# First loads reordered, norm weights loaded to all rows, and more idle products on TensorE

**Profile.** How to read it: one execution, slowest core, us unless ns; L and a number is a source line. 1 busy time by engine, 2 the same in 40 slices (tenths; PEclk the granted TensorE clock), 3 DMA queues, 4 the chain that set the end, 5 groups by cost and what they waited for, 6 DMA issues and landing times.

```text
span 1297.5 us, 21249 instructions
## 1 busy us (share of the span) xinstructions
PE 1252.0 (96%) x8627; PEld 709.1 (55%) x8627; DVE 579.4 (45%) x1120; ACT 293.2 (23%) x524; POOL 14.2 (1%) x38
## 2 busy tenths in 40 slices
PE   9999999999999999999999999999999999999996
PEld 8999999999983343334433333333333333343332
DVE  5898999986955232322322222232222222232231
ACT  5444444445641010111101110011001010011011
POOL 1000000000000000000000000000000000000000
PEclk9999999999999999999999999999999999999999
DMA  9553453355799999999999999999999999999995
GB/s 356 196 189 136 165 182 139 139 187 207 266 407 423 427 430 429 433 429 431 430 429 432 429 432 432 432 431 431 433 429 432 433 432 431 430 433 425 427 429 223
DMA packets 29097, 467.47 MB, mean 360 GB/s; under 512 B 4442, under 2 KB 5386, under 8 KB 6652
## 3 DMA queue, kind: packets, MB, share of 16 engines
q1 hardware_dynamic: 29051, 466.82, 86.2%
HBM read 465.17 MB, written 1.64 MB: 360 GB/s over the span
## 4 chain that ended last, share of the span: by engine, by line
PE 66%; DMA 31%; DVE 2%; issue 0%; ACT 0%; DVEq 0%; SPq 0%; POOL 0%; POOLq 0%
PE pb L914 19%; PE pb L646 18%; PE pb L941 10%; DMA work<-in_w_gate_up 9%; DMA split_w<-in_w_gate_up 7%; DMA work<-in_w_down 4%; DMA late_w<-in_w_down 4%; DMA split_w<-in_w_down 4%; PE pb L971 3%; DMA late_w<-in_w_gate_up 2%; PE pb L864 2%; PE pb L807 2%; PE pb L587 1%; PE pb L733 1%; PE pb L735 1%; PE pb L734 1%
## 5 line engine op out<-in xcount | busy, mean ns | idle before, releaser
L1811 DVE TENSOR_SCALAR work<-pb 64x512 f32<-64x512 f32 x64 | 43.7, 683 | 522.0 <-PE pb L921 520.9
L914 PE MATMUL pb<-work,ubuf 128*64 128x512 f32 x1024 | 230.9, 604 | 14.2 <-DMA work<-in_w_gate_up 14.2
L646 PE MATMUL pb<-parts,whi 128*128 128x272 f32 (+1 forms) x1248 | 204.1, 285 | 0.0
L646 PEld LDWEIGHTS pb<-parts,whi 128*128 128x128 f32 x1248 | 172.4, 188 | 2.8 <-issue 2.8
L914 PEld LDWEIGHTS pb<-work,ubuf 128*64 128x64 f32 x1024 | 74.8, 139 | 158.2 <-issue 145.4
L1333 DVE TENSOR_TENSOR wlo<-work,whi 128x1024 fp32r<-128x1024 f32 x104 | 126.5, 1223 | 31.0 <-ACT whi L1074 30.2
L1074 ACT ACTIVATE whi<-work 128x1024 fp32r<-128x1024 f32 x104 | 109.9, 1061 | 107.2 <-PE pb L646 84.4
L914 PE MATMUL pb<-split_w,ubuf 128*64 128x512 f32 x544 | 119.9, 593 | 6.6 <-DMA split_w<-in_w_gate_up 6.6
L646 PE MATMUL pb<-parts,wlo 128*128 128x272 f32 (+1 forms) x624 | 126.1, 283 | 0.0
L941 PE MATMUL pb<-work,ubuf 128*64 128x512 f32 x544 | 123.6, 596 | 0.7 <-DMA work<-in_w_down 0.2
L914 PE MATMUL pb<-late_w,ubuf 128*64 128x512 f32 x480 | 107.5, 601 | 8.0 <-DMA late_w<-in_w_gate_up 8.0
(11 more groups left out here) (272 smaller groups left out, 1232.4 us busy)
## 6 DMA issues: line engine op xcount, KB each, us to landing
work<-in_w_gate_up SPq DMA_DIRECT2D x27, 4096.0 KB, 29.7
late_w<-in_w_gate_up SPq DMA_DIRECT2D x14, 4096.0 KB, 30.5
work<-in_w_down SPq DMA_DIRECT2D x13, 4096.0 KB, 29.0
split_w<-in_w_gate_up SPq DMA_DIRECT2D x13, 4096.0 KB, 30.8
work<-in_w_in SPq DMA_DIRECT2D x39, 1024.0 KB, 4.8
late_w<-in_w_down SPq DMA_DIRECT2D x6, 4096.0 KB, 27.3
split_w<-in_w_down SPq DMA_DIRECT2D x6, 4096.0 KB, 29.1
work<-in_w_gate_up SPq DMA_DIRECT2D x10, 2048.0 KB, 20.9
```

The costliest lines, as they stand in the source:

```text
L646: ins = pe.matmul(pb[:, bank + j, 0:TALL - t0], w[:, x, k * UNIT + j * P:k * UNIT + (j + 1) * P], of, start=first and w is whi and of is x ...
L914: ins = pe.matmul(pb[u * SLOTS:(u + 1) * SLOTS, bank, :], xT[:, 2 * i + k, :], w[:, k, u * HID:(u + 1) * HID], start=(i == 0 and k == 0), ...
L1811: dve.tensor_scalar(hg, pb[0:SLOTS, 4 + s, :], LIMIT, None, ALU.min).then_inc(min_rdy, 1)
```

**Old kernel.**

- median of 3 executions: 1299.15 us
- lowest and highest: 1297.8 and 1300.94 us
- span of the profiled execution: 1297.5 us
- PE busy: 1252.0 us (96%)
- DVE, ACT, POOL busy: 579.4, 293.2, 14.2 us
- DMA: 467.47 MB, mean 360 GB/s
- the chain that ended last: PE 66%, DMA 31%, DVE 2%

**Reference program.**

```python
def rmsnorm(x, w):
    x32 = x.astype(jnp.float32)
    y = x32 * lax.rsqrt(jnp.mean(x32 * x32, axis=-1, keepdims=True) + EPS)
    return (y * w.astype(jnp.float32)).astype(x.dtype)
...
def token_mixer(h, w_in, dw_w, dw_b, ln_w, ln_b, w_conv_out, b_conv_out, gn_w, w_ret_out, w_mix_out):
    Bsz, L, _ = h.shape
    z = h @ w_in
...
    a, b = jnp.split(z_conv, 2, axis=-1)
    u = a * jax.nn.sigmoid(b)
    u = causal_depthwise_conv(u, dw_w, dw_b)
...
    meta = jnp.broadcast_to(meta_tokens[None].astype(x.dtype), (Bsz, N_META, x.shape[-1]))
    h = jnp.concatenate([meta, x], axis=1)
    for layer in range(DEPTH):
        h = h + token_mixer(rmsnorm(h, norm_mix_w[layer]), w_in[layer], conv_dw_w[layer],
...
        h = h + moe_ffn(rmsnorm(h, norm_ffn_w[layer]), w_router[layer], b_router[layer],
                        w_gate_up[layer], b_gate_up[layer], w_down[layer], b_down[layer])
    out = rmsnorm(h, norm_final_w)
```

**Change tried.** The tokens are issued first, then the norm weights as one load that repeats the row for all 128 partitions in SBUF, then the meta tokens, both halves of the first weight unit, and the parameters. The two spreading products and their semaphore are gone; VectorE waits for the load and reads the weights in SBUF. The idle products were 3 and 4 around the spreading products; they are 14 in one run, 2 after each of the three turned tiles and 3 after the parameters.

```diff
-        wrow = [dflat[32 * c:32 * c + 1, 4 * D:4 * D + 512] for c in range(2)]
-        wmb = pb[:, 2:4, :].rearrange("p a b -> p (a b)")
+        wmb = dflat[:, 4 * D:5 * D]
...
-            for c in range(2):
-                sp.dma_start(wrow[c], a["norm_mix_w"][0:1, c * 512:(c + 1) * 512]).then_inc(wmb_in, 16)
             xr = a["x"][0].rearrange("(t p) n -> p t n", p=P)
             for t in range(TT):
                 sp.dma_start(hx[:, t, :], xr[:, t, :]).then_inc(x_in[t], 16)
+            sp.dma_start(wmb, a["norm_mix_w"][0:1, :].to_broadcast([P, D])).then_inc(wmb_in, 16)
             sp.dma_start(hm[0:META, :], a["meta_tokens"]).then_inc(meta_in, 16)
...
             half_unit(0, begun)
+            half_unit(1, landed[place(0)[0]])
             rows = {0: a["conv_dw_w"][0].rearrange("w (c p) -> (w c) p", p=P)}
...
-            half_unit(1, landed[place(0)[0]])
...
             pe.wait_ge(masked, 2)
-            keep_busy(3, 0)
-            pe.wait_ge(wmb_in, 16 * 2)
-            for c in range(2):
-                ins = pe.matmul(pb[:, 2 + c, :], ones[32 * c:32 * c + 1, :], wrow[c], start=True, stop=True)
-            ins.then_inc(wmb_done, 1)
-            keep_busy(4, 0)
+            keep_busy(14, 0)
             for t in (0, 1, 2):
                 pe.wait_ge(xn_done, t + 1)
...
                 ins.then_inc(cols, 1)
+                keep_busy(2, 0)
             pe.wait_ge(par_in, 16 * 8)
             for r, n in enumerate((P, P, NPAR - 2 * P)):
                 copyT(pb[:, 3, r * P:r * P + n], prow[0:n, r, :], n).then_inc(cols, 1)
+            keep_busy(3, 0)
             pe.wait_ge(colse, 3)
...
-            dve.wait_ge(wmb_done, 1)
+            dve.wait_ge(wmb_in, 16)
```

More of the change, by code:

```diff
@@ L233, in build_block @@
         x_in, meta_in, wmb_in = [sem(f"x_in{t}") for t in range(TT)], sem("meta_in"), sem("wmb_in")
-        begun, wmb_done = sem("begun"), sem("wmb_done")
+        begun = sem("begun")
         eid_in, par_in, bias_in, tab_in, rout_in, nwb_in = (sem(n) for n in ("eid_in", "par_in", "bias_in", "tab_in", "rout_in", "nwb_in"))
```

**Outcome.** About level: a run takes 0.21% more time than it did.

| | before | changed |
|---|---|---|
| median | 1299.15 us (11 runs, 1297.8 to 1301.62) | 1301.01 us (11 runs, 1298.25 to 1305.58) |
| ratio to before | | 1.0021, 95% interval 1.0011 to 1.0031 |
| span of the profiled execution | 1297.5 us | 1300.3 us |
| PE busy | 1252.0 us | 1251.8 us |
| second projection begins (chain) | 21.95 us | 23.25 us |

The changed kernel is slower by 1.9 us between the medians where 2.6 us less were forecast (the ratio says 0.21%, which is 2.7 us, and its interval of 0.11 to 0.31% is clear of no change). The busy time of no engine tells it; the head does. First the chain of waits of the changed kernel, start, duration and what; it answers to the earlier trace rows.

The account below looks back on a forecast made before the run. The first 14 us were taken as bound by the tokens' load, then TensorE; transposes 1.2 us sooner plus 1.8 us from first products made 3.0 us, 2.6 us counted, giving 1296.5 us, range 1293 to 1301.

Parts of the forecast that it names:

- The norm weights land near 7.2 us: Head loads: the 512 KB norm load adds about 1.5 us, eating the earlier tokens' 0.7 us; no gain and no loss.
- TensorE's rate doubles on the way: TensorE in the head: 14 idle products in one run double its rate; transposes end about 1.2 us sooner, seven idle products included.
- The first products save 1.8 us: First projection: its first 24 products, 3.6 us at the slow rate, save 1.8 us at the doubled rate.
- The rest of the kernel only shifts: Everything behind the first 14 us: moves with the head, with no gain or loss of its own.
- The way to the other side: TensorE slow through transposes: seven idle products cost 3.7 us, first run ends 0.9 us late; 1302 us; slower had chance 0.19.

**Why the prediction was wrong.**

**The main cause** is the load of the norm weights. Filling 128 rows it moves 512 KB, and VectorE, which waits for it with its first scaling, starts at 8.92 us where it started at 7.34. With the loads alone changed and about as many idle products as before, the kernel took 1300.49 us against 1299.14 (ratio 1.0011, interval 1.0002 to 1.002), and the second projection, the first work behind the head, began at 23.14 us against 21.95. With the idle products alone it took 1299.59 us, which isn't clear of no change, and the second projection began at 20.66 us, 2.59 us sooner than in the changed kernel (23.25 us). The forecast had counted on the idle products, through TensorE's rate, for its whole gain, and in the time they gave none: the nine that stand between and behind the transposes took 3.02 us of the changed kernel's path, more than the faster transposes saved (5.53 us down to 3.94).

**The norm weights land near 7.2 us, just ahead of the old start of the scaling at 7.34, so no gain and no loss: this step failed.** It took the bytes up to this load and divided them by the DMA rate, as if loads were finished one after the other. The load landed at 8.9 us. With the load made from 128 different rows it still landed at 8.2 us, when 2.13 MB had moved and not only the 1.57 MB issued up to it. The repeated row took the rate, 373 and 352 GB/s in two microseconds with different rows, down to about 210 GB/s; that is worth 0.1 to 0.7 us more, and two executions with the same repeated row landed at 8.35 and 8.9 us, as far apart. The Trainium skill, page "DMA: Bandwidth & Descriptors", section "Queues, rings and completion order", says that one copy is split over several rings and that completion isn't first in, first out. The 0.3 to 0.6 MB that had moved beyond what was ahead agrees with it, though the traces here don't show the single rings.

**TensorE's rate doubles on the way, and the transposes with the idle products end 1.2 us sooner: the rate did double, but this term of the sum was mis-sized.** Half of 5.53 us, less seven idle products of two records at 0.13 us, is 0.9 us by the forecast's own figures, and there are nine idle products between and behind the transposes, not seven. In the profiled execution the transposes took 3.94 us for 5.53 and these idle products 3.02 us: together 6.96 us, 1.43 us more than before and not 1.2 us less. About 1.2 to 1.4 us of this miss is the clock, full at their start and at 0.50 from 11.4 to 14.9 us. The rest stays where the clock doesn't fall: with the old loads they took 5.60 us together, the idle products 2.40 us of it, so even then the term was nothing and not 1.2 us. And the nine weren't what brought the rate: with the old loads and only two more idle products, all ahead of the transposes, the transposes took 3.82 us and the second projection began at 19.34 us, 1.32 us sooner than with one more there and the nine (one execution each), with a time of 1297.65 us against 1299.29 (the interval holds no change).

What set the fall isn't settled. In the changed kernel TensorE was empty for 1.96 us (8.30 to 10.26) before it; with the loads alone it was empty for 4.29 us, and the clock fell inside that stretch; with 20 idle products first there was no fall; but with other rows loaded there was none either, over an empty stretch of 2.56 us. The Trainium skill, page "TensorE: Matmul & The Clock Gate", section "What's actually happening", says that the throttled state is the default, that the monitor's window runs free of the kernel, and that the point of the change varies from run to run. Two runs with the same idle products agree: 28 records took 6.21 us in one and 4.94 us in the other.

**The first products save 1.8 us: right.** The first projection's 48 products took 6.03 us and not 7.74, 1.71 us less. The saving was real and was more than spent ahead of it: +1.58 +1.43 -1.71 = +1.30 us.

**The rest of the kernel only shifts: wrong by 0.7 us.** At the first expert product of the chain the changed kernel is 407.25 - 405.19 = 2.06 us late, not 1.30. Most of the rest is one stage. The 192 products of the convolution's last projection, 64 of them in each line here, are 0.121 us apart in the changed kernel and 0.118 us in the one before. The groups of the kernel before and of the changed one over that stage (record, count, busy, mean ns):

```profile
L762 PE MATMUL pb<-cvlo,whi 128*128 128x256 f32 x64 | 17.9, 279 | 0.0
```

```profile
L757 PE MATMUL pb<-cvlo,whi 128*128 128x256 f32 x64 | 18.3, 286 | 0.0
```

The busy times overlap, so the spacing is read from the chain: the stage's first product to the next stage is 22.63 us (328.26 to 350.89) before and 23.25 us (329.57 to 352.82) changed. The unchanged kernel run again needed 383.17 us from the second projection to the experts, and with two more idle products 383.23; the changed kernel and four variants of it (one with the idle products alone, one with the loads alone) needed 383.9 to 384.0 us. So it isn't a chance of one execution, and neither part of the change is its only cause. The four variants ran on one chip and the two shorter ways on another, so that it goes with the program is likely, but not shown, and which property of the program it would be was not found. It takes back over half of the 1.29 us that the idle products alone had gained, and the 2.06 us that it makes with the head is close to the measured 1.86. Behind the first expert product the changed kernel needs another 0.7 us (1300.3 - 407.25 = 893.05, before 892.3), but the unchanged kernel run again needed 893.1, so that isn't the change's.

**The way to the other side** in the prediction, 1302 us through a TensorE slow all through the transposes, was near in its time, and that was partly luck. In the profiled execution the transposes started at the full rate and only 3.4 us behind their start were slow. The first run of idle products, slow nearly to its end (6 or 7 records touch each microsecond up to 8 us), ended at 8.30 us and not at 9.6: 0.27 us a record had been read off runs of 6 and 8, and over 28 it was 0.22. The late load, which the forecast had counted as nothing, was no part of it.

**The clock of the single executions** bears on the time too. The changed kernel's times spread over 7.3 us and those of before over 3.8. Its four executions with a mean granted clock of 0.990 or 0.991 took 1303.14 to 1305.58 us; the seven at 0.992 to 0.994 took 1298.25 to 1302.09, with a median of 1300.77. In the kernel with two more idle products the two executions at 0.990 and 0.991 took 1301.26 and 1301.17 us, and the eight at 0.993 to 0.996 at most 1298.35. None of 40 executions of the kernel before beside the variants was under 0.992. So executions with more slow time exist and are the long ones; in which stretch they were slow is on record only for the profiled one. A head read from one trace is therefore one draw, and the step from it to a median is good to about a microsecond only.

**What to carry to other kernels.**

A load that repeats a small row for all partitions cost its full written size in the queue here, and more, since the rate fell; on the path of the first instruction that reads it, two 2 KB rows and two products of TensorE (2.1 us, over well before the scaling's other input was there) were cheaper. Estimate the landing of an early load from all bytes that will move by then, those issued right behind it too. Idle products are only cheap where TensorE would have been empty: ahead of the first wait they cost nothing, but between two stages of the path each is paid in full, at 0.22 us where the clock is full and at twice that where it isn't. Two more ahead of the transposes left the head 1.32 us shorter than three more there and nine behind. And a head gained in one trace is not yet a gain in the median: look at the clock of every execution.

**What the runs showed of the hardware.**

- While a load read one 4 KB row for 128 partitions the DMA moved 213 and 209 GB/s in two successive microseconds; with 128 different rows of the same size in its place it moved 373 and 352.
- The granted clock of a stretch isn't a safe sign of the rate at the start of a program. In the kernel before it reads 1.00 at 14 us, where eight products take 2.18 us, and 1.00 at 20 us, where they take 1.17. In the changed kernel it reads 0.50 where transposes take 1.71 us for eight, and 1.00 where they take 1.09.
- In the kernel before TensorE went through 5.53 us of nothing but transposes at the slow rate and was at the full rate only about 3.5 us into the products that followed. With two more idle products ahead of them 27 transposes took 3.82 us, and the granted clock didn't fall.
- Products of the same form and operands were spaced 0.118 or 0.121 us apart through a whole stage, the same in both traces of the unchanged kernel; whether the program or the chip decides is open.
- The mean granted clock of one kernel's executions went from 0.990 to 0.994, and its four executions at 0.990 or 0.991 were its longest, 1303.14 to 1305.58 us of 1298.25 to 1305.58.
